# One float32 product per k tile for the core's own rows, with weight buffers from one pool and the chunks in another order

## The edit

The twelve chunks of own rows are no longer split. PE multiplies the loaded weights `w_raw` with a float32 copy of the own columns, `xof`, one product per k tile in place of three. `xof` is made on DVE in place of the two copies `xoh` and `xol`. The five keys and values chunks and the four projections are split as before (`SPLIT`). Of the own chunks, the eight that hold gates (`PLAIN`) are evacuated without the factor `rstd_o`; the factor goes into the sigmoid's scale and into later products.

The buffers are ten units of one pool. A split half takes two (raw and low share one, high takes the other), an unsplit one takes one. Before it splits, ACT waits for the half that held the second unit. `za`, `g0`, `g1`, `qa`, `g2` now stand between the chunks of keys and values. The sums for the sample row's keys are added in a ring of three buffers and turned in pairs, and `stat_s` is new: it spreads the sample row's norm factor. `p1/0` comes before `p0/1`.

```diff
-CHUNKS = ["ka", "mem", "va", "qa", "kv1", "kv2", "za", "q12", "q3m", "kv3", "zbm",
-          "g0", "g1", "g2", "g3", "g4", "g5", "p0", "p1"]
+CHUNKS = ["ka", "mem", "va", "za", "g0", "kv1", "g1", "qa", "kv2", "g2", "q12", "q3m", "kv3", "zbm", "g3", "g4", "g5"]
-SLOTS = 5
+SLOTS = 10
+SPLIT = ["ka", "mem", "va", "kv1", "kv2", "p0", "p1", "o0", "o1"]
+PLAIN = ["za", "g0", "g1", "g2", "zbm", "g3", "g4", "g5"]
...
-mem.0/1 stat_t Vka.2 L5 H5 Vka.0 Vka.1 Vka.3 NM
+mem.0/1 stat_t Vka.2 L5 H5 Vka.0 Vka.1 Vka.3 NM stat_s
...
+g1/1 Vg1.0
+kv1.3 Vkv1.2 turn_k1 H16
...
+qa/1 L17 Vqa.0
+kv1.5 Vkv1.4 turn_qa
...
+g4/0 PT4 N5 C4 E5 SB2
+g4/1 PT5 S6 EB C5 SM1 Vg4.0
+g5/0 NSB SM2 E6 S7 PV4 H34
+g5/1 N6 EM PV5 PT6 E7 Vg5.0 root_a H35
+SB3 C6 N7 PT7 gate_a L34 turn_oa C7 NSM SM3
+p0/0 SB4 SM4 PV6 PV7 L35 gate_b
+p1/0 turn_ob H36 L36 H37 L37 residual sig_g H38 MA0
+p0/1 L38 MA1
+p1/1 H39 MB0 L39
+turn_m0 MB1 H40
+o0/0 turn_m1 L40 H41
...
+        xof = sb("x_own", [128, KT, ROWS])
...
-    KEY_UNITS = U["kv2", 0] + 1
+    KEY_UNITS = U["va", 3] + 1
...
+                    if c not in SPLIT:
                         pe.wait_ge(s_own, 2)
+                        pe.wait_ge(*raw_at(m))
                     for k in range(HK):
                         kt = HK * h + k
+                        if c not in SPLIT:
+                            last = pe.matmul(out[0:ROWS, :], xof[:, kt, :], w_raw[IN_SLOT[m]][:, k, :], start=(kt == 0), stop=(kt == KT - 1))
                         else:
+                            last = three_products(c, j, m, k, kt, out)
...
+                elif s == "stat_s":
+                    pe.wait_ge(s_rstd, 2)
+                    use_misc(s)
+                    pe.matmul(misc[:, 0:1], ones[r, :], rstd_o[r, 0:1], start=True, stop=True).then_inc(s_mr, 1)
...
+                if HI_AFTER[m] is not None:
+                    wait_free(act, HI_AFTER[m])
...
-                    act.activation(gates[0:ROWS, 0:3, :], gates[0:ROWS, 0:3, :], ACT.Sigmoid).then_inc(s_sig, 1)
+                    act.activation(gates[0:ROWS, 0:3, :], gates[0:ROWS, 0:3, :], ACT.Sigmoid, scale=rstd_o[0:ROWS, :]).then_inc(s_sig, 1)
```

More of the change, by code:

```diff
@@ L64 @@
 mem.0/0 H4 L4
-mem.0/1 stat_t Vka.2 L5 H5 Vka.0 Vka.1 Vka.3 NM
+mem.0/1 stat_t Vka.2 L5 H5 Vka.0 Vka.1 Vka.3 NM stat_s
 mem.1 RM Vmem.0
[L67 to L108, removed]
+va.0 Vmem.1 turn_ka Pka1
+va.1 turn_mem Vva.0
+za/0 H10
+va.2 Vva.1 sum0 L10
+za/1 Vza.0
+va.3 Vva.2 H11 L11
+g0/0
+g0/1 Vva.3 Vg0.0
+kv1.0
+kv1.1 Vkv1.0
+g1/0
+kv1.2 Vkv1.1
+g1/1 Vg1.0
+kv1.3 Vkv1.2 turn_k1 H16
+qa/0 L16
+kv1.4 Vkv1.3 H17
+qa/1 L17 Vqa.0
+kv1.5 Vkv1.4 turn_qa
+kv2.0 Vkv1.5 lam
+g2/0 Vkv2.0 S0 E0
+g2/1 S1 Vg2.0
+q12/0 N0 E1 SA1 PT0
+q12/1 C0 N1 S2 PT1 turn_k2 Vq12.0 SA2 EA NSA C1 E2 PV0
+q3m/0 sum1
+q3m/1 N2 turn_q12 Vq3m.0 S3 PT2
+kv3/0 E3
+kv3/1 C2 PV1 turn_q3m N3
+zbm/0 Vkv3.0 SA3 turn_k3
+zbm/1 S4 SA4 SB1 Vzbm.0
+g3/0 PT3 PV2
+g3/1 N4 C3 S5 E4 PV3 Vg3.0
+g4/0 PT4 N5 C4 E5 SB2
[9 more added lines that the diff above has]
+o0/0 turn_m1 L40 H41
+o1/0 L41
+o0/1 root_y
 o1/1 half_y
@@ L145, in build_kernel @@
     PJ = {k: n + 1 for n, k in enumerate(ENDED)}
-    SMALL = ["stat_t", "lam", "turn_qa", "turn_ka", "turn_mem", "turn_k1", "turn_k2",
-             "turn_q12", "turn_q3m", "turn_k3", "sum_ka", "sum_va", "sum_kv1", "sum_kv2", "SA1", "SA2", "SA3", "SB1", "SB2",
+    SUMS = [f"sum{i}" for i in range(len(ADDED) // 2)]
+    SMALL = SUMS + ["stat_t", "stat_s", "lam", "turn_qa", "turn_ka", "turn_mem", "turn_k1", "turn_k2",
+             "turn_q12", "turn_q3m", "turn_k3", "SA1", "SA2", "SA3", "SB1", "SB2",
              "SB3", "SM1", "SM2", "SM3", "PT4", "PT5", "turn_oa", "turn_ob"]
@@ L161, in build_kernel, with take @@
                 LAST_USE[HALF_AT[s[0], h]] = i
[L163 to L170, removed]
+    IN_SLOT, AFTER, HI_SLOT, HI_AFTER, NTH = [], [], [], [], []
+    held, loads = {}, [0] * SLOTS
+    def take(m):
+        free = [x for x in range(SLOTS) if x not in held]
+        slot = free[0] if free else min(held, key=lambda x: LAST_USE[held[x]])
+        before = held.get(slot)
+        held[slot] = m
+        return slot, before
+    for m, (c, _) in enumerate(HALVES):
+        slot, before = take(m)
+        loads[slot] += c != "ka"
         IN_SLOT.append(slot)
         AFTER.append(before)
-        held[slot] = m
-    NTH = [IN_SLOT[:m + 1].count(IN_SLOT[m]) for m in range(NH)]
+        NTH.append(loads[slot])
+        slot, before = take(m) if c in SPLIT else (None, None)
+        HI_SLOT.append(slot)
+        HI_AFTER.append(before)
     PARTS = {0: [(0, 1), (1, 2), (2, 4)]}
     TWO = [(0, 2), (2, 4)]
-    PARTS_BEFORE = [sum(len(PARTS.get(x, TWO)) for x in range(m)) for m in range(NH + 1)]
+    SPLIT_AT = []
+    for x in PLAN:
+        if isinstance(x, str) and x[0] == "H" and x[1].isdigit():
+            mm = int(x[1:].partition("p")[0])
+            if mm not in SPLIT_AT:
+                SPLIT_AT.append(mm)
+    PARTS_BEFORE = {m: sum(len(PARTS.get(x, TWO)) for x in SPLIT_AT[:n]) for n, m in enumerate(SPLIT_AT)}
     XPARTS = [(0, 1), (1, 2), (2, 4), (4, 6), (6, 8)]
@@ L980, in small @@
                     act.activation(srow[0:OWN, at:at + n], misc[0:OWN, 0:n], ACT.Copy).then_inc(s_mf, 1)
-                elif s.startswith("sum_"):
+                elif s == "stat_s":
                     written(s)
-                    i = SUMMED.index(s[4:])
-                    act.activation(srow[r, CW * i:CW * i + CW], misc[r, :], ACT.Copy, scale=rstd_o[r, :]).then_inc(s_mf, 1)
+                    act.activation(srstd, misc[:, 0:1], ACT.Copy).then_inc(s_mf, 1)
+                elif s.startswith("sum"):
+                    written(s)
+                    for i, c in enumerate(ADDED[2 * int(s[3]):2 * int(s[3]) + 2]):
+                        n = SUMMED.index(c) if c in SUMMED else 0
+                        to = srow[r, CW * n:CW * n + CW] if c in SUMMED else of_chunk(c)[r, :]
+                        last = act.activation(to, misc[SROW * i:SROW * i + 1, :], ACT.Copy)
+                    last.then_inc(s_mf, 1)
                 elif s == "turn_mem":
```

172 lines of the change are left out of this document (95 added, 77 removed).

## The computation

```python
h = rms_norm(x, g_norm) @ w_in          # x: 512 prompt rows and 8 sample rows, D_MODEL = 1024
qa, ka, va, za, qkv_b, zb, qm, zm, gates = jnp.split(h, IN_SPLIT_POINTS, axis=-1)
...                                     # o_a, o_b, o_m: softmax attention on these and on caches
p_a = (o_a.reshape(b, t, A_WIDTH) * jax.nn.silu(za)) @ w_proj_a
...                                     # p_b and p_m in the same way
g = jax.nn.sigmoid(gates).reshape(b, t, N_BRANCH, D_MODEL)
mixed = g[:, :, 0] * p_a + g[:, :, 1] * p_b + g[:, :, 2] * p_m
return x + mixed @ w_out                # then the final rms_norm
```

## The kernel as it stood

| what | value |
|---|---|
| median of three runs | 258.04 us (257.17 to 262.07) |
| the profiled execution | 259.46 us |
| its span on the slowest core, core 0 | 257.6 us |
| spans of the eight cores | 248.4 to 257.6 us |
| PE busy | 237.7 us, 92% of the span, 1180 instructions |
| DVE busy | 179.3 us, 70% |
| ACT busy | 145.5 us, 57% |
| moved by DMA | 55.10 MB, mean 214 GB/s |

### One profiled run, no edit

The page is one execution under the profiler, slowest core; times in us unless marked ns, Lnnn a source line. Parts: engine busy times, 40 slices in busy tenths (PEclk is TensorE's granted clock), DMA queues, the critical chain, the costliest instruction groups (busy, mean ns, idle before and its releaser), DMA issues.

```text
span 257.6 us, 3145 instructions; the slowest of 8 cores (248.4 to 257.6 us)
## 1 busy us (share of the span) xinstructions
PE 237.7 (92%) x1180; PEld 161.8 (63%) x1180; DVE 179.3 (70%) x259; ACT 145.5 (57%) x222; POOL 11.2 (4%) x26
## 2 busy tenths in 40 slices
PE   8959993999999999999969999999999999989991
PEld 8738872687847889974545665456666666745450
DVE  0546991795875308978997689484998877298962
ACT  2446677645464303537645976602997898633652
POOL 4000000000410000014000000000000000000000
PEclk9999998599999999999997999959999999799998
DMA  6899999772037450079999989606698658529301
GB/s 124 200 263 304 325 317 347 281 248 102 0 112 286 145 215 0 3 254 295 346 307 313 350 323 277 245 0 193 233 312 305 211 219 299 229 67 321 145 0 41
DMA packets 10123, 55.10 MB, mean 214 GB/s; under 512 B 1520, under 2 KB 1672, under 8 KB 4734
## 3 DMA queue, kind: packets, MB, share of 16 engines
q1 hardware_dynamic: 8974, 51.62, 60.6%
q0 software_dynamic: 1136, 3.31, 4.2%
HBM read 53.92 MB, written 1.00 MB: 213 GB/s over the span
## 4 chain that ended last, share of the span: by engine, by line
PE 64%; DMA 20%; SPq 7%; ACT 4%; DVE 2%; issue 1%; DVEq 0%
PE pj L547 30%; DMA keys_values<-in_x_rows 10%; DMA w_raw<-in_weights 10%; PE o_a L547 6%; PE o_bm L547 5%; PE scores L547 3%; ACT w_hi L884 2%; PE o_a L797 2%; SPq L398 2%; SPq L402 2%; PE o_bm L811 2%; SPq L394 1%; PE misc L588 1%; PE misc L633 1%; PE o_a L661 1%
## 5 line engine op out<-in xcount | busy, mean ns | idle before, releaser
L1105 DVE TENSOR_TENSOR w_lo<-w_raw,w_hi 128x1024 fp32r<-128x1024 f32 x80 | 93.6, 1219 | 11.6 <-ACT w_hi L884 11.2
L884 ACT ACTIVATE w_hi<-w_raw 128x1024 fp32r<-128x1024 f32 x80 | 79.6, 1050 | 29.1 <-DMA w_raw<-in_weights 29.0
L547 PE MATMUL pj<-w_hi,xoh 128*65 128x512 f32 x96 | 40.8, 425 | 0.3 <-DVE w_lo L1105 0.3
L547 PE MATMUL pj<-w_hi,xol 128*65 128x512 f32 x96 | 39.2, 408 | 0.0
L547 PE MATMUL pj<-w_lo,xoh 128*65 128x512 f32 x96 | 39.1, 408 | 0.0
L547 PEld LDWEIGHTS pj<-w_hi,xoh 128*65 128x65 f32 x96 | 13.6, 141 | 14.1 <-issue 6.2
L547 PEld LDWEIGHTS pj<-w_lo,xoh 128*65 128x65 f32 x96 | 13.5, 141 | 9.8 <-issue 1.2
L547 PEld LDWEIGHTS pj<-w_hi,xol 128*65 128x65 f32 x96 | 13.6, 142 | 7.9 <-issue 1.1
L1123 DVE SCALAR_TENSOR_TENSOR after_r<-w_raw,tiny,after_r 128x512 f32<-128x512 f32 x21 | 15.8, 751 | 3.5 <-DMA w_raw<-in_weights 2.9
L547 PE MATMUL pj<-w_hi,xh 128*128 128x512 f32 (+1 forms) x32 | 11.0, 343 | 0.0
L547 PE MATMUL pj<-w_hi,xl 128*128 128x512 f32 (+1 forms) x32 | 10.8, 338 | 0.0
(11 more groups left out here) (351 smaller groups left out, 456.5 us busy)
## 6 DMA issues: line engine op xcount, KB each, us to landing
w_raw<-in_weights SPq DMA_DIRECT2D x40, 1024.0 KB, 6.6
keys_values<-in_x_rows SPq DMA_DIRECT2D x4, 512.0 KB, 24.4
after_r<-in_x_t SPq DMA_DIRECT2D x3, 514.0 KB, 12.6
after_r<-in_weights SPq DMA_DIRECT2D x3, 512.0 KB, 13.1
m_raw<-in_mem_t SPq DMA_DIRECT2D x1, 1024.0 KB, 18.3
after_r<-in_mem_rows SPq DMA_DIRECT2D x1, 1024.0 KB, 24.7
after_r<-in_x_t SPq DMA_DIRECT2D x2, 257.0 KB, 5.6
after_r<-in_weights SPq DMA_DIRECT2D x2, 256.0 KB, 6.7
```

Of the source, the lines that this page charges most:

```text
L547: last = pe.matmul(to, a, b, start=(kt == 0 and n == 0), stop=(kt == KT - 1 and n == 2))
L884: act.activation(w_hi[:, IN_SLOT[m], a:b, :], src, ACT.Copy).then_inc(s_hi, 1)
L1105: dve.tensor_tensor(w_lo[:, IN_SLOT[m], a:b, :], raw, w_hi[:, IN_SLOT[m], a:b, :].bitcast(f32), ALU.subtract).then_inc(s_lo, 1)
```

## Timing with the edit

Change in run time: +15.2%.

The changed kernel takes 297.19 us, the median of ten executions, against 259.81 us for the kernel before in ten executions beside it. The ratio is 1.152, with a 95% interval of 1.1445 to 1.1603: about 15% slower. The forecast was 290.

A forecast was written before the change was run, and what follows sets the result against it. PE's work, and its waits at the end, were taken to set the time. Terms 15.5 - 2.0 + 2.4 + 1.6 + 1.6 + 12.7 = +31.8 on the profiled 259.5 gave 291.3, median about 290 us; range 277 to 300.

The forecast's parts named there:

- The products, +15.5: Twelve own chunks on PE: eight float32 products replace 24 float32r ones, 1.29 us more per chunk, 15.5 us in all.
- the wait, -2.0: At L990, PE's wait for a copy that ACT made late behind splits goes away, 2.0 us less.
- `stat_s`, +2.4: Tiny product directly behind `stat_t` in bank `misc`: PE must wait for ACT's reading of `stat_t`, 2.4 us more.
- Two banks, +1.6: At `kv1.3` and `kv1.5`, PE waits for evacuation of the bank the chunk just ended used, twice, 1.6 us more.
- the attention's small waits, +1.6: `SB2` waits for ACT to empty `misc`, about 1.0 us; `SM1` waits for `C5`, 0.6; together 1.6 us more.
- The end, +12.7: Behind the last own half, work loses its cover and PE waits on ACT and DVE: 12.7 us more.
- T: End of the last own half, `g5/1`: about 234 us by the forecast's terms, 218.2 before.
- a rival of chance 0.12: Late gathers or a low clock: pages 4 us late give 294; half-speed products at the end, up to 300; chance 0.12.
- DVE and ACT 50 us less busy: Sign to look for over the whole kernel: DVE and ACT each some 50 us less busy.
- The end is hidden: ACT and DVE stand ready earlier or waits overlap, so the end's 12.7 shrinks towards 0: 277 to 283; chance 0.23.
- Not slower: Freed engines let PE run without gaps at full clock throughout; all 22 us won would give 252; chance 0.05.
- Products dearer: A float32 pair of the own chunks takes 0.93 in place of 0.86: 7 us more, 297; chance 0.05.

The follow-up runs named there:

- the filling: Changed kernel with short groups of unread products (9, 7, 13, 7) in PE's four long waits of the end: 289.40 us, one kept execution, against 297.23 beside it.
- the pages mended: Changed kernel with SP holding back weight halves behind kv2's output transfers until both page gathers landed: 288.54, 289.35 and 290.28 us in the kept executions.
- the first experiment: Kernel before with its order, buffers and banks kept and only the twelve own chunks unsplit: 273.88 us against 260.18, ratio 1.053.
- the mended order: Changed kernel with `stat_s` later, page gathers before the weights, and both parts of the end reordered: 278.91 us in the one kept execution.

## Review

### Why the forecast held, and where it was off

The measured 297.2 lies at the upper edge of the part to which the forecast gave 0.55 (284 to 297): two terms were missing from the sum, and another stretch came out cheaper than its terms, which was luck.

**The products, +15.5, with the wait, -2.0: right.** Alone in the old order they cost 13.7 us (12.5 by the mean spans), forecast 13.5. A chunk is 6.87 us in the chain, forecast 6.88. The wait at L647 leaves 0.6 (L680 in the changed kernel) where I had it gone: the term was 1.4, not 2.0.

**`stat_s`, +2.4: right**, 2.5 by the rows at its place, in the mean over the cores; what taking it away alone gives in the total was not settled.

**Two banks, +1.6, and the attention's small waits, +1.6: right.** 0.8 and 0.7 at L575; 1.1 at L706 and 0.6 at L735.

**The end, +12.7: the waits right, the clock missing.** I had waits of 6.7 us ahead of `p0/0`, measured 4.0 and 1.9 with small ones around them, and `p0/0` at T+10.6, measured at T+11.1 (253.87 less 242.8, where L545 ends on core 0). I had 1.7 before `p0/1`, 4.0 before `turn_m0` and 2.4 before `o0/0`; the rows are 1.9 at L867, 3.8 at L773 and 1.9 at L883. T to the end was to be 55.8; it is 56.8 on core 0, and from the start of the last own product 58.6 in the mean. With the clock kept up it is 55.6 from there. So the failing step is that the sum put the clock at nothing and left it to a rival of chance 0.12, which had it at up to 5 us. It cost about 3: of the 6.6 us of clock that the filling won back, 2.6 to 3.6 stood on the path. The rule that the forecast cites from the Trainium skill (page "TensorE: Matmul & The Clock Gate", section "Loop structure matters more than you think"), that long waits leave the array slow behind them, pointed the right way: the rows behind the 4.0 us wait show it. I should have charged it in a sum that adds four waits of 2 to 4 us.

**The gathers: a rival that came true.** I gave it, together with the clock, a chance of 0.12, with pages needed 13 us behind `kv2`. On core 0 `kv2` ends at 144.6, the second gather lands at 162.6, 18.0 behind it, and PE's product is due at 163.5; with 4.5 us of DVE's steps between, the pages were needed some 14 us behind `kv2`. The wait was 3.8, and the whole of it 5.2 us. The "4 us late" was right, and what was wrong was to leave it out of the sum. The rows before give 10.4 us from issue to landing, as the median of the two; it counts from the issue, which the new place of `lam` puts at 2.2 and 3.5 us behind `kv2`, so even gathers as fast as before would have left hardly any room. The heavier queue added 2.5 us in the mean to the second one, and the forecast saw that part alone.

**What is left over.** These two misses are 5.2 + 3 = some 8 us; the median missed by 7.2. With the pages mended the stream is only 11.9 us longer than before, where the terms without them say 15.4, so it came out 3.5 cheaper. Of this 1.3 shows already in the first experiment, whose stream is 12.8 us longer than before where 15.5 less a wait of 1.4 are 14.1. It is not clock won back: 4.3 us of clock are lost in that stream and 4.6 in the one with the pages mended, against 4.4 before. Where it comes from was not tested, and the kernels ran at different times, with the kernel before at 250.6 to 253.2 beside them. Nor was it tested what the 8 to 10 us are that the mended order has over the old one. They lie in the end, which is 48.4 us against 38.8: waits on DVE stay there (2.5, 2.1, 1.8), and 6.0 us of clock are lost against 2.0.

**T near 234** was off on core 0, 242.9, by its late inputs (5.8) and the pages; on the other seven it is 229 to 235. **DVE and ACT 50 us less busy** was right, 53.9 and 46.0, and worth nothing: neither set the time. "The end is hidden" (0.23) fell: on core 0 no wait of the end was shorter by more than 0.5 than forecast. Five cores waited 2.2 before `turn_m0` in place of 4.0, but they came there no earlier than core 0 did by more than 0.3. "Not slower" fell: the granted clock went down, not up. "Products dearer" fell with 6.87.
